# Half-depth weight blocks of 512 columns for the convolution and the first input projections

**Profile.** How to read it: one execution, slowest core, us unless ns; L and a number is a source line. 1 busy time by engine, 2 the same in 40 slices (tenths; PEclk the granted TensorE clock), 3 DMA queues, 4 the chain that set the end, 5 groups by cost and what they waited for, 6 DMA issues and landing times.

```text
span 3733.3 us, 31629 instructions
## 1 busy us (share of the span) xinstructions
PE 2921.9 (78%) x10954; PEld 1572.4 (42%) x10954; DVE 2195.2 (59%) x4418; ACT 603.0 (16%) x1468; POOL 1781.6 (48%) x1556
## 2 busy tenths in 40 slices
PE   6999998866789978956766667898988946776677
PEld 3457577545334456642222222345645722222222
DVE  1331158888685786376666653567625586666643
ACT  1220012223113100111111111110023111111111
POOL 0000013326554673057777777446300177777776
PEclk8999999777899998979999999999999979999999
DMA  6665557877996898499999999889836599999998
GB/s 204 227 214 192 199 195 265 287 246 254 338 343 222 322 393 318 169 321 363 365 361 364 361 364 361 303 327 351 317 132 209 181 329 364 365 373 358 350 371 337
DMA packets 402369, 1111.98 MB, mean 298 GB/s; under 512 B 37151, under 2 KB 91615, under 8 KB 401444
## 3 DMA queue, kind: packets, MB, share of 16 engines
q0 software_dynamic: 223024, 811.71, 59.2%
q1 hardware_dynamic: 179188, 298.25, 22.8%
HBM read 1105.55 MB, written 4.29 MB: 297 GB/s over the span
## 4 chain that ended last, share of the span: by engine, by line
PE 45%; DMA 19%; POOL 12%; DVE 12%; issue 8%; ACT 3%; another core or an unknown queue 0%; POOLq 0%; SPq 0%; DVEq 0%; ACTq 0%
PE PS L506 32%; POOL ring L1093 12%; DMA ring<-in_peer_v,eidx 11%; PE PS L574 9%; DVE ring L1464 4%; DMA wring<-in_w_in 4%; DMA ring<-in_peer_u,eidx 2%; ACT work L1108 1%; DVE work L1546 1%; PE PS L595 1%; PE PS L811 1%; PE PS L819 1%; DVE work L1552 1%; DMA wring<-in_conv_out_w 1%; DVE work L1976 1%
## 5 line engine op out<-in xcount | busy, mean ns | idle before, releaser
L1093 POOL DMA_INDIRECT ring<-in_peer_u,eidx x768 | 867.8, 1130 | 1327.0 <-DVE small L1595 381.9
L574 PE MATMUL PS<-ring,diag 128*128 128x512 f32 x2112 | 1040.3, 621 | 481.1 <-DMA ring<-in_peer_v,eidx 341.5
L1464 DVE SCALAR_TENSOR_TENSOR ring<-ring,xn_peer 128x1024 f32<-128x1024 f32 x768 | 930.7, 1222 | 540.3 <-DMA ring<-in_peer_u,eidx 513.7
L1093 POOL DMA_INDIRECT ring<-in_peer_v,eidx x768 | 903.8, 1177 | 463.0 <-issue 163.9
L574 PEld LDWEIGHTS PS<-ring,diag 128*128 128x128 f32 x2112 | 370.8, 193 | 1140.0 <-issue 805.0
L506 PE MATMUL PS<-wring,xnT 128*128 128x512 f32 (+2 forms) x1600 | 684.9, 590 | 23.6 <-issue 16.3
L506 PE MATMUL PS<-xnT,wring 128*128 128x128 f32 (+1 forms) x2896 | 494.7, 333 | 47.9 <-DMA wring<-in_w_in 36.9
L506 PEld LDWEIGHTS PS<-xnT,wring 128*128 128x128 f32 x2896 | 444.8, 196 | 96.5 <-DMA wring<-in_w_in 43.1
L506 PEld LDWEIGHTS PS<-wring,xnT 128*128 128x128 f32 x1600 | 307.5, 196 | 393.1 <-issue 384.5
L1136 ACT ACTIVATE diag<-const,small 128x128 f32<-128x128 f32 x528 | 202.5, 400 | 1014.3 <-PE PS L574 718.2
L506 PE MATMUL PS<-wring,work 128*128 128x512 f32 (+2 forms) x768 | 320.7, 580 | 19.0 <-DMA wring<-in_conv_out_w 5.2
(11 more groups left out here) (188 smaller groups left out, 1651.0 us busy)
## 6 DMA issues: line engine op xcount, KB each, us to landing
wring<-in_w_in SPq DMA_DIRECT2D x128, 1024.0 KB
wring<-in_w_mod SPq DMA_DIRECT2D x48, 1024.0 KB
wring<-in_peer_wq SPq DMA_DIRECT2D x24, 1024.0 KB
wring<-in_ab_w_in SPq DMA_DIRECT2D x13, 1024.0 KB
wring<-in_conv_out_w SPq DMA_DIRECT2D x12, 1024.0 KB
wring<-in_w_out SPq DMA_DIRECT2D x12, 1024.0 KB
ring<-in_peer_u,eidx POOLq DMA_INDIRECT x768
ring<-in_peer_v,eidx POOLq DMA_INDIRECT x768
```

The costliest lines, as they stand in the source:

```text
L574: ins = pe.matmul(PS[:, b + c, :], diag[:, state["summed"] % ND, :], ring[:, m % NG, 512 * c:512 * c + 512], start=(k == SUMS[r, t][0]), s ...
L1093: pool.indirect_dma_start(ring[:, m % NG, :], None, tables[kind], bass.IndirectOffsetOnAxis(ap=eidx[:, r % 2, t, k:k + 1], axis=0))\
L1464: v.scalar_tensor_tensor(out=slot, in0=slot, scalar=1.0, in1=xn_peer[:, t, :], op0=ALU.mult, op1=ALU.mult, accum_out=hid[:, t, k:k + 1]).t ...
```

**Old kernel.**

- time, median of 3 runs: 3686.22 us (3675.53 to 3704.11)
- span of the profiled execution: 3733.3 us
- TensorE matmul busy: 2921.9 us (78%)
- VectorE busy: 2195.2 us (59%)
- GpSimd busy: 1781.6 us (48%)
- queue of gathered rows, share of 16 DMA engines: 59.2%
- queue of weights, share of 16 DMA engines: 22.8%
- chain that ended last, by engine: TensorE 45%, DMA 19%, GpSimd 12%, VectorE 12%, issue 8%, ScalarE 3%

**Task.**

```python
p = xn @ wl                                  # wl: (1024, 10240)
h, b_gate, c_gate = p[..., CIN_OFF:CB_OFF], p[..., CB_OFF:CC_OFF], p[..., CC_OFF:GATE_OFF]
conv = (b_gate * depthwise_conv(c_gate * h, conv_w)) @ conv_out_w      # kernel of 3 taps
...
qa, ka, va, qb, kb, vb, z = jnp.split(h @ ab_w_in, splits, axis=-1)    # ab_w_in: (1024, 3328)
...
u = u_emb[eidx]                              # 128 experts per token, rows of 1024
hid = jax.nn.gelu(jnp.einsum('td,thkd->thk', xc, u))
out = jnp.einsum('thk,thkd->td', gate * hid, v_emb[eidx])
```

**Change tried.** The convolution's matrices and blocks 0, 1 and 3 to 6 of `ab_in` are cut like the others: 512 columns at half depth. `columns` takes a pair of slots and makes two products of 256 columns from it. The order in the convolution becomes two products each of `ch`, `cc` and `cb`, then (run 0) two steps of the modulation; ScalarE's copy of `ch` alternates between two buffers.

```diff
-        for n in range(4):
+        for n in range(2):
             for name, off in (("ch", 4 * D), ("cc", 6 * D), ("cb", 5 * D)):
-                out.append(((f"{name}{r}", n), "w_in", l, off + n * WB, off + (n + 1) * WB, None))
+                halves(f"{name}{r}", "w_in", l, off + 2 * WB * n, off + 2 * WB * (n + 1), 2 * n)
             if r == 0:
-                halves("mod1_0", "w_mod", 1, 2 * WB * n, 2 * WB * (n + 1), 2 * n)
+                halves("mod1_0", "w_mod", 1, 4 * WB * n, 4 * WB * (n + 1), 4 * n)
...
-    cols("ab_in", "ab_w_in", 0, 0, 7 * WB)
+    halves("ab_in", "ab_w_in", 0, 0, 2 * WB)
+    out.append((("ab_in", 2), "ab_w_in", 0, 2 * WB, 3 * WB, None))
+    halves("ab_in", "ab_w_in", 0, 3 * WB, 7 * WB, 3)
...
             def columns(name, n, key):
 
-                i, w = weights(name, n)
-                b = rot((*key, n))
-                for j in range(2):
-                    ins = sumk(PS[:, b, j * S:(j + 1) * S],
-                               [(w[:, kk, j * P:(j + 1) * P], xnT[:, kk, :]) for kk in range(KD)])
-                done(ins, *key, n)
-                release(i)
+                blocks, w = halves(name, n)
+                for m in range(2):
+                    b = rot((*key, n + m))
+                    for j in range(2):
+                        c = (2 * m + j) * P
+                        ins = sumk(PS[:, b, j * S:(j + 1) * S], [(w(kk, c, c + P), xnT[:, kk, :]) for kk in range(KD)])
+                    done(ins, *key, n + m)
+                release(*blocks)
...
-                for n in range(4):
+                for n in range(0, 4, 2):
                     for name in ("ch", "cc", "cb"):
                         columns(f"{name}{r}", n, (name, r))
                     if r == 0:
-                        modulation(1, 0, n)
+                        for m in range(2):
+                            modulation(1, 0, n + m)
...
-                    if n:
-                        act.wait_ge(*at("conv_in", r, n - 1))
-                    copy(E[:, 0:512], bank("ch", r, n), "read", "ch", r, n)
-                    if r == 0:
-                        modulation(1, 0, n)
+                    if n > 1:
+                        act.wait_ge(*at("conv_in", r, n - 2))
+                    copy(E[:, 512 * (n % 2):512 * (n % 2) + 512], bank("ch", r, n), "read", "ch", r, n)
+                    if r == 0 and n % 2:
+                        for m in range(n - 1, n + 1):
+                            modulation(1, 0, m)
```

More of the change, by code:

```diff
@@ L612, in first_block @@
                 wait_norm("ab")
-                for n in range(2):
-                    columns("ab_in", n, ("qaT",))
+                columns("ab_in", 0, ("qaT",))
                 i, w = weights("ab_in", 2)
@@ L622, in first_block @@
                 release(i)
-                for n in range(3, 7):
+                for n in (3, 5):
                     columns("ab_in", n, ("qkbT",))
@@ L1016, in _ @@
                 ("ab_in", 0): [(load_bias, 0), (load_bias, 1)],
-                ("ab_in", 4): [(load_rows, "c_norm")],
+                ("ab_in", 5): [(load_rows, "c_norm")],
                 ("ab_in", 9): [(load_bias, 2), (load_bias, 3)],
@@ L1945, in branches @@
                     v.wait_ge(*at("read", "ch", r, n))
-                    mul(g[:, :, 1:S + 1], bank("cc", r, n).rearrange("p (a b) -> p a b", a=2), E[:, 0:512].rearrange("p (a b) -> p a b", a=2))
+                    mul(g[:, :, 1:S + 1], bank("cc", r, n).rearrange("p (a b) -> p a b", a=2),
+                        E[:, 512 * (n % 2):512 * (n % 2) + 512].rearrange("p (a b) -> p a b", a=2))
                     same("dve", "read", "cc", r, n)
```

**Estimate beforehand.** It took TensorE as the limit in the first mixer, VectorE's fixed order in the second and saturated DMA in the third. The terms 14 - 3 - 11 summed to 0, so 3686 us, range 3660 to 3714.

**After the run.** Change in run time: +0.73%.

The changed kernel took 3710.77 us (median of 6; 3702.16 to 3718.74), the kernel before 3685.65 us (median of 6). The ratio is 1.0073, 95% interval 1.0048 to 1.0097: slower by 25 us, 18 to 36 us by the interval.

A forecast was written before the change was run, and what follows sets the result against it.

The forecast's parts named there:

- This step of the prediction: First mixer: two modulation steps back to back leave TensorE idle 8.4 us twice, 2.97 of them already there: +14 us.
- the third mixer's -11 us: Third mixer's convolution: five late weight blocks come in 40 us instead of 55, minus 4 us waiting on a whole pair.
- forecast: from 95 to 130: Third mixer: with 2 KB pieces beside 4 KB gathered rows, weights get a third of DMA, 130 GB/s instead of 95.
- the 35 us in which blocks did not wait: Third mixer: the same 161 matmuls take 55 us where DMA is saturated and 35 us after it.
- The second mixer's term: Second mixer: weights are late, but VectorE waits only 3.23 us for TensorE at the last block; gain 3 us at most.
- the case that the prediction named for a slower kernel: Late stretches: gathers lose what weights gain, VectorE follows; 23 us added to the 14, 3723 us; slower by over 1%: 0.12.
- The first projections: First projections of the next block run beside a busy TensorE; nothing counted there.

**Why the prediction was wrong.**

**The main cause of the slowdown is in the first mixer: two modulation steps in a row empty the weight ring.** With its convolution alone changed the kernel took 3697.45 us against 3683.62 of the kernel before (+14 us, ratio 1.0039, 1.0018 to 1.0059); with it alone put back the change cost only 7 us (3690.81); and with one single block put between the two steps, while the other blocks kept the new form, the time fell from 3710.77 to 3697.36 us. A modulation step takes TensorE 2 us and uses two slots, half the ring. As long as 21 us of single blocks stood between steps, the next loads had time. Now the second step's 2 MB are issued only as the last columns end (349.50 us), TensorE idles 5.75 us, and the same happens again with 6.85 us. The convolution stage of that mixer grew from 95.6 to between 111 and 114 us in the profiles that have the change there.

**This step of the prediction held, and came so close partly by luck.** It reckoned 4.19 MB at 330 GB/s, 12.7 us, and from that 8.4 us of idle time twice, of which 2.97 us were there already: +14 us. In the trace of the whole change the loads took 13.3 us and the stage +15.6 us: 12.6 idle, and 3.1 because the two delayed steps ran at half clock, which the sum left out.

**The step that failed is the third mixer's -11 us**, which was to cancel it: 15 us gained because five late blocks would come in 40 us in place of 55, and 4 us lost by waiting for a whole pair. What comes behind the columns it put at nothing. From that mixer's first projection to its conv_out product it took 285.2 us with pairs (mean of three profiles, 282.7 to 288.5) against 278.7 with single blocks (four, 276.0 to 282.7): +6.5 us where -11 was forecast. These profiles are few and their ranges touch, but none comes near -11. In three parts:

- The first column product comes 5.8 us later. Most of it is TensorE's wait for the first whole pair, 4.6 to 5.4 us, where the first single block came without one; 4 us had been reckoned.
- The columns take 99.3 us in place of 104.6: 5.3 us gained, not 15.
- TensorE then waits 8.5 us in place of 2.6 before the conv_out product: 6.0 us that the sum did not have.

The weights' rate is not what failed. It rose from 95 to 122 GB/s in this mixer and from 90 to 118 in the second (forecast: from 95 to 130). The Trainium skill (DMA: Bandwidth & Descriptors, section "Queues, rings and completion order") says that an engine goes round-robin between its queue rows and changes only at packet boundaries. The risen share agrees with turns in which the weights' part has grown; but what this profile counts as packets are single runs of a weight row (512 fewer per block), and how many of them make a turn no run shows.

What failed in the second part is that the other blocks were taken to run as before. With single blocks only the first four or five were late; in the profile that the prediction was read from, the last seven then ran in 48.6 us without a break. With pairs, TensorE waited before the third and the fifth pair too (5.32 and 3.99 us). A pair is issued only when the one two places before it is released, and so has one pair's product, some 14 us, to arrive in; the fifth took 17.8 us (2596.43 to 2614.20), beside a burst of gathered rows. This reason is read from the trace; no run changes the ring to test it. The prediction also took the 35 us in which blocks did not wait for a stretch after the saturation, while its row has a DMA share of 1.01 at 356 GB/s there.

The third part a run shows. With pairs, the last two cb blocks come one behind the other. VectorE cannot close block 2 before the first of them, then has six expert rows (8.23 us) and block 3 to do, and TensorE waits for it. When those six rows were done ahead of VectorE's wait for cb block 2, all else unchanged, the wait fell from 8.53 to 1.36 us, now for weights, and the stage took 276.8 us in one profile: the extra 6 us were gone, but not 11 us gained.

**The second mixer's term (at most -3 us) was about right**: from its first gate product to its conv_out product it took 235.0 us on average with single blocks (three profiles, 233.5 to 236.4), 230.2 us with pairs (five, 227.0 to 231.9), -4.8 us. TensorE itself finished its columns in 101.8 us in place of 119.4, but VectorE was the limit, as had been read from its wait of 3.23 us at the last block: with pairs the conv_out product starts 18.6 us after VectorE takes up cb 2, in all five profiles, and TensorE waits 11.8 us for it. VectorE's waits for gathered rows grew from 6.0 to 14.7 us, which is the beginning of the case that the prediction named for a slower kernel (the gathers lose what the weights gain). But they did not come last, since VectorE still waited 1.6 to 5.0 us for cb 2 in all five, and the 23 us of that case did not come.

**The first projections** count for nothing, as assumed: with the attention behind them 828.8 us with single blocks (three profiles), 827.9 us with pairs (five).

With the stage lengths of all profiles the sum is +17.1 (first mixer: 112.7 against 95.5 us) - 4.8 + 6.5 = +18.8 us, at the low end of the measured 18 to 36 us. The 6 us or so up to the median difference were not found in any stage: the two long expert stages scatter by as much from profile to profile (786.8 to 805.2 us for the first, apart from the first profile's 823.0), and no run tells more.

**What to carry to other kernels.**

When blocks that are waited for and released in pairs go through a ring of two pairs, each item hides the load of only the next one: an item with little work and a full load must not stand next to another such, whatever the transfers gain in width. And where a block feeds a second engine that has fixed other work between its steps, look at the order in which the last blocks come and at what that engine must still do after the last; a faster first engine only waits for it. A higher transfer rate gains time only on blocks that are late, and which blocks are late has to be worked out again for the new order.

**What the runs showed of the hardware.**

TensorE's granted clock fell to its lower level in the new gaps: 1.00 (2.4 GHz) while the columns and the first modulation step ran, then 5.75 us without a matmul, then 0.50 (1.2 GHz) over the whole second step (357.5 to 361.6 us), and 1.00 again in the 5 us from 362.8. The step took 3.64 in place of 1.95 us. The Trainium skill (TensorE: Matmul & The Clock Gate, "Part 1: The HAM clock gate") names just these two levels, the lower for an engine that has been idle, and the trace agrees. So a gap of 5.75 us cost 7.4 us.

Twice the piece size did not double the weights' rate beside the gathered rows: it rose from 90 to 118 GB/s in the second mixer, while the DMA engines moved 393 GB/s (1342 to 1423 us, before) and 402 GB/s (1360 to 1440 us, after) in all. By the difference, 303 to 284 GB/s, about two thirds of the gain were taken from the gathered rows.
